# Hybrid streaming encoder layer: x of main tiles 2 and 3 kept on chip in the opening, and the x loads two tiles ahead made to wait for a gated product

## The chip, the cores and the metric

The kernel runs on the 8 cores of one Trainium2 chip. Each core works on its own part of the sequence and on its own sample, and no core waits for another. The metric is the device time in microseconds (us) of the slowest core. The median of three runs of the kernel before is 1328.97 us (1324.84 to 1330.13).

## The reference, cut to what matters

```
u  = rms_norm(h, g_in) @ w_in            # 1024 -> 5376 columns: q, k, v of two mixers, 2 SiLU gates, 2 merge gates
oa = window attention (8 q heads, 2 kv heads, 2 chunks back);  ob = band attention (8 heads, 8 chunks back)
branch_a = (oa * silu(za)) @ w_o_win;    branch_b = (ob * silu(zb)) @ w_o_band
h  = h + (sigmoid(ga) * branch_a + sigmoid(gb) * branch_b) @ w_out
y  = h + sigmoid(rms_norm(h, g_ple) @ w_ple_gate) * (p @ w_ple)
```

Sequence 2 x 16384, model width 1024, chunks of 64, heads of 64. The weights are float32 in memory and bfloat16 on chip.

## The kernel before

Each core handles 37 tiles of 128 rows: 4 halo tiles (keys and values of the rows ahead of its own), 32 main tiles (`m[0]` to `m[31]`) and one sample tile. The position in the whole list is `li`, so `m[0]` is `tiles[4]` and `m[3]` is `tiles[7]`. A tile passes through three stages:

- `P` (`stage_P`) is the input projection. Its stationary operand is `xT`, the transposed x times `g_in`, in bfloat16. It is 84 matmul steps of 8 (x = sum of squares, q = queries, keys and values, z = the SiLU gates, g and h = the merge gates), written into one of five PSUM banks `psmm` each. `tg`, `zs`, `vb`, `qkn` are what is taken out of these banks by ScalarE (ACT) and VectorE (DVE).
- `A` (`stage_A`) is attention: scores `pss` (one buffer), `ET` = exp(scores), products `pso`, and the gated product, in which GpSimd (POOL) multiplies the attention output `ont` into `zs`. Its last piece for a tile is called `zs..B1`.
- `Z` (`stage_Z`) is the rest: `zs` is transposed into `actT`, then `W_ow` and `W_ob`, whose merged sum is `mbuf`; `mbuf` is transposed into `actT` for `W_out`, which is added onto the float32 x in `xb`; the sum is transposed again for `W_pg`, then `W_pl`, and `y` is stored from `xb`.

From main tile 3 on (`t["dmaT"]`) the transposes of `qkn`, `zs` and `mbuf` are DMA transposes, issued by SP (`dmaT`, L561), and ACT then scales `kaT` and `kbT`. Before that tile TensorE (PE) makes them through the identity matrix.

Two loads bring a tile's x in. `issue_loadT` (L472) loads transposed x into `xT` (two buffers) from a POOL queue, and POOL then multiplies it by `g_in`; this product is called the g_in product below. `issue_load` (L490) loads x itself into `xb` (three buffers) from SP. For the halo tiles and `m[0]` to `m[2]`, `make_xT` (L478) makes `xT` on chip from `xb` instead; `m[2]`'s goes into `mbuf`, and only its q and z parts read it there, since `mbuf` is wanted by `Z(m[0])`. The weights are loaded in the opening by POOL, one after another.

The order on each engine is not the order in which the stages are written. Every operation is noted with what it reads and writes (`S.ins`, `S.group`), and `reschedule` (L210) then orders each engine's list by its own estimates of durations and latencies, the operation that can start first going first. The estimate for a DMA transpose is the `lat_override` in `dmaT`. At run time each engine works through its list strictly in order and waits where an operand is not there.

Of the kernel before, what the change touches and what calls it, by code (L numbers as in the profile page):

```python
# [358 lines left out]
def build(NT, stage=9):  # L359
    nc = bass.Bass("TRN2", target_bir_lowering=False, dynamic_dma_scratch_size=4096)  # L360
    S = Sched()
    TPC = NT * 128
    RA_, RB_ = 3, 6
    NXB = 3
# [27 lines left out]
    def sb(name, shape, dt):  # L392
        return es.enter_context(nc.sbuf_tensor(name, list(shape), dt))
# [11 lines left out]
    gTin, gTple, gcol, hmask = cons[:, 0:8], cons[:, 8:16], cons[:, 16:20], cons[:, 20:24]  # L405
# [4 lines left out]
    xb = [xball[:, i, :] for i in range(NXB)]  # L410
    xT = [sb(f"xT{i}", [128, D], BF16) for i in range(NXT)]
    pT = [sb(f"pT{i}", [128, PLE], BF16) for i in range(2)]
    mbuf = sb("mbuf", [128, D], BF16)
# [4 lines left out]
    zs = [sb(f"zs{i}", [128, D], BF16) for i in range(2)]  # L418
# [5 lines left out]
    st = sb("st", [128, 232], F32)  # L424
# [10 lines left out]
    t1 = t1t[:]  # L435

    def bc3(ap2, n):
        k = ap2.shape[1]
        return ap2.unsqueeze(2).to_broadcast([128, k, n])

    def v3(ap2, inner):
        return ap2.rearrange("p (a b) -> p a b", b=inner)

    tiles = []
# [13 lines left out]
    def warr(nbytes):  # L458
        cumb[0] += nbytes
        return 4.0 + cumb[0] / 330e3  # L460

    early2 = [True]

    def xT_of(t):
        if t["kind"] == "halo":
            return ET[t["li"]][:], f"ET{t['li']}"
        if t["kind"] == "main" and t["n"] == 2 and early2[0]:
            return mbuf[:], "mbuf_e"
        ti = t["li"] % NXT
        return xT[ti][:], f"xT{ti}"  # L470

    def issue_loadT(t):  # L472
        ap_, res_ = xT_of(t)
        S.ins("pool", "dma_start", out=ap_, in_=t["xT"], w=[res_], dma=("ldT" + res_, 1), lat_override=5.0)
        S.ins("pool", "tensor_tensor", out=v3(ap_, 128), in0=v3(ap_, 128), in1=bc3(gTin, 128),
              op=ALU.mult, r=[res_, "gTin"], w=[res_], est=1.9)

    def make_xT(t):  # L478
        ap_, res_ = xT_of(t)
        bi = t["li"] % NXB  # L480
        cst, cres = next_scr()
        cst = cst.bitcast(BF16)
        S.ins("dve", "tensor_copy", out=cst, in_=xb[bi], r=[f"xb{bi}"], w=[cres], est=0.7)
        trx, trres = next_tr()
        S.group("pe", [("transpose", (trx[:, c * 128:(c + 1) * 128], cst[:, c * 128:(c + 1) * 128], ident[:]), {})
                       for c in range(8)], r=[cres, "ident"], w=[trres])
        S.ins("dve", "tensor_tensor", out=v3(ap_, 128), in0=v3(trx[:, 0:1024], 128), in1=bc3(gTin, 128),
              op=ALU.mult, r=[trres, "gTin"], w=[res_], est=1.25)

    def issue_load(t, early=False):  # L490
        bi = t["li"] % NXB
        S.ins("pool" if early else "sp", "dma_start", out=xb[bi], in_=t["x"], w=[f"xb{bi}"], dma=(f"lde{bi}" if early else f"ld{bi}", 1),
              lat_override=6.0, arr=warr(128 * D * 4) if early else 0.0)

    def issue_load3(i):
# [3 lines left out]
    def issue_pload(t):  # L499
        pi = t["li"] % 2  # L500
        S.ins("pool", "dma_start", out=pT[pi][:], in_=t["p"], w=[f"pT{pi}"], dma=(f"ldp{pi}", 1), lat_override=4.0)

    def wload(ri):
        c0_, c1_ = WPIECES[ri]
        S.ins("pool", "dma_start", out=W_in[ri].rearrange("p c n -> p (c n)"), in_=w_in[ri],
              w=[f"W_in_r{ri}"], dma=(f"w_in_r{ri}", 1), lat_override=5.0, arr=warr(D * (c1_ - c0_) * 4))

    def wload_rows(dst, src, nm, c0_, c1_):
        S.ins("pool", "dma_start", out=dst[:, c0_:c1_, :].rearrange("p c n -> p (c n)"),
              in_=src[:, c0_ * D:c1_ * D],  # L510
              w=[f"{nm}{c}" for c in range(c0_, c1_)], dma=(f"w_{nm}{c0_}", 1), lat_override=5.0,
              arr=warr((c1_ - c0_) * 128 * D * 4))
# [7 lines left out]
          dma=("c_cons", 1), arr=6.0)  # L520
# [10 lines left out]
    for col in (1, 3):  # L531
# [3 lines left out]
          r=["gkwb"], w=["gkwb"])  # L535
    S.ins("dve", "tensor_scalar", out=gkbb, in0=gkbb, scalar1=8.0, scalar2=None, op0=ALU.mult,
          r=["gkbb"], w=["gkbb"])
# [4 lines left out]
    def next_tr():  # L542
        bank, res = next_mm()
        return bank.bitcast(BF16), res

    def inproj_ct(t, col0, ncols):
        bank, bres_ = next_mm()
        xa, xares = xT_of(t)
        ri = WPIECES.index((col0, col0 + ncols))
        for g0 in range(0, 8, INPROJ_SPLIT):  # L550
            calls = []
            for c in range(g0, g0 + INPROJ_SPLIT):
                calls.append(("matmul", (bank[:, 0:ncols], xa[:, c * 128:(c + 1) * 128], W_in[ri][:, c, :]),
# [4 lines left out]
    def next_scr():  # L558
        return S.valloc(SCR)

    def dmaT(dst, src, sres, dres):  # L561
        S.ins("sp", "dma_start_transpose", out=v3(dst, 128) if dst.shape[1] > 128 else dst, in_=src, r=sres, w=dres,
              dma=("tr_" + dres[0], 1), lat_override=1.4)

    def qknorm(t, bank, bres, c0, nh, dst, dst_res, sscol, kvf_ap=None, gtab=None, permute=False, kvres="kvf_b"):
        w = 64 * nh
# [28 lines left out]
    def stage_P(t, parts="xqzgh"):  # L595
        kind = t["kind"]
        vt = t["vt"]
        bi = t["li"] % NXB
        X, xres = xb[bi], f"xb{bi}"
        par = t["li"] % 2  # L600
        p4 = t["li"] % 4
        o = 58 * p4
# [10 lines left out]
        def p_x():  # L613
            S.boost = P_BOOST
            dmp, dres = next_scr()
            S.ins("act", "activation", out=dmp.bitcast(BF16), in_=X[:], func=AF.Square, accum_out=st[:, o + 52:o + 53],
                  r=[xres], w=[dres, f"st_xs{p4}"], est=1.25)
            S.ins("dve", "tensor_scalar", out=st[:, o + 52:o + 53], in0=st[:, o + 52:o + 53], scalar1=1.0 / 1024.0,
                  scalar2=EPS, op0=ALU.mult, op1=ALU.add, r=[f"st_xs{p4}"], w=[f"st_xs{p4}"])
            S.ins("dve", "tensor_tensor", out=st[:, o + 53:o + 56], in0=st[:, o + 52:o + 53].to_broadcast([128, 3]),  # L620
                  in1=xcon[:], op=ALU.mult, r=[f"st_xs{p4}", "xcon"], w=[xr])
            S.ins("pool", "tensor_tensor", out=st[:, o + 56:o + 58], in0=st[:, o + 53:o + 55], in1=mhalf[:, 0:2],
                  op=ALU.pow, r=[xr, "mhalf"], w=[rxr])
            S.boost = 0
# [56 lines left out]
        if "x" in parts:  # L681
            p_x()
# [251 lines left out]
    def pg_fold():  # L934
        for c in range(8):
            S.ins("dve", "tensor_scalar", out=W_pg[:, c, :], in0=W_pg[:, c, :], scalar1=gTple[:, c:c + 1],
                  scalar2=None, op0=ALU.mult, r=["gTple", f"W_pg{c}"], w=[f"W_pg{c}"], est=0.37)
# [5 lines left out]
    def P(t, parts="xqzgh"):  # L943
        S.cur = ("P", t["li"])
        stage_P(t, parts)

    def A(t):
        S.cur = ("A", t["li"])
        for _ in stage_A(t):
            pass  # L950

    def Z(t, part=2):
        S.cur = ("Z", t["li"])
        stage_Z(t, part)

    m = mains
    for i in range(3):
        make_xT(halos[i])
# [8 lines left out]
    S.ins("pool", "dma_start", out=stage[:, 0:2304], in_=tabd, w=SB_ + SA_, dma=("c_tb", 1), lat_override=5.0,  # L967
          arr=warr(128 * 2304 * 4))
    make_xT(halos[3])
    make_xT(m[0])  # L970
    make_xT(m[1])
    P(halos[1], "q")
    P(halos[2], "q")
    P(halos[3], "x")
    issue_load(tiles[6], True)
    P(halos[3], "q")
    P(m[0], "x")
    P(m[1], "x")
    for ri in range(5, len(WPIECES)):
        wload(ri)  # L980
    wload_rows(W_ow, w_ow, "W_ow", 0, 4)
    wload_rows(W_ob, w_ob, "W_ob", 0, 4)
    wload_rows(W_out, w_out, "W_out", 0, 4)
# [18 lines left out]
    P(m[1], "g")  # L1002
    P(m[0], "h")
    P(m[1], "h")
    A(m[2])
    early2[0] = False
    issue_loadT(tiles[6])
    issue_loadT(tiles[7])
    pg_fold()
    Z(m[0], 1)  # L1010
    P(m[2], "gh")
    issue_load(tiles[7])
    issue_pload(m[2])
    Z(m[1])
    issue_load(tiles[8])
    P(m[3])
    issue_loadT(tiles[8])
    issue_pload(m[3])
    A(m[3])
    Z(m[2])  # L1020
# [3 lines left out]
    porder = mains + [samp]  # L1024
    for k in range(4, len(porder)):
        t = porder[k]
        P(t)
        issue_pload(t)
        if t is samp:
            S.cur = ("C", t["li"])  # L1030
            for _ in stage_C():
                pass
        A(t)
        if k + 2 < len(porder):
            issue_loadT(porder[k + 2])
        Z(t)
        if k + 2 < len(porder):
            issue_load(porder[k + 2])

    dma_keys = sorted({o.dma[0] for s_ in S.streams.values() for o in s_ if o.dma is not None})  # L1040
    sems = {e: es.enter_context(nc.semaphore(f"s_{e}")) for e in Sched.ENGS}
# [112 lines left out]
```

How the kernel before makes its waits and increments, by code:

```python
    def emit_stream(self, eng, e):  # L316
        seen = {}
        for o in self.streams[eng]:
            waits = {}
            for d in o.deps:
                if d.dma is None and d.eng == eng:
                    if eng == "pe" or not SAME_ENGINE_SYNC:
                        continue
                k = id(d.sem)
                if seen.get(k, -1) >= d.val:
                    continue
                if k not in waits or waits[k][1] < d.val:
                    waits[k] = (d.sem, d.val)
            wl = list(waits.values())
            for sem, val in wl:
                seen[id(sem)] = val
            hook = None
            if ATTACH_WAIT and wl and o.dma is None:
                s0, v0 = wl.pop()
                hook = (lambda inst, s0=s0, v0=v0: inst._wait_ge(s0, v0))
            for sem, val in wl:
                e.wait_ge(sem, val)
            res = o.fn(e, hook)
            if o.dma is not None:
                lst = res if isinstance(res, (list, tuple)) else [res]
                assert len(lst) == o.dma[1], (len(lst), o.dma)
                for i_ in lst:
                    i_.then_inc(o.sem, 16)
            elif o.signal:
                last = res[-1] if isinstance(res, (list, tuple)) else res
                last.then_inc(o.sem, 1)
# [717 lines left out]
        @block.sync  # L1064
        def _(e):
            S.emit_stream("sp", e)
            for k, tot in S.dma_tot.items():
                e.wait_ge(dsems[k], tot)
```

## Time and profile before

| | |
|---|---|
| median of three runs | 1328.97 us |
| profiled execution, device time | 1318.02 us |
| its span, slowest core (7) | 1316.2 us |
| spans of the eight cores | 1305.3 to 1316.2 us |
| PE busy | 1191.4 us (91%) |
| DVE, ACT, POOL busy | 55%, 49%, 36% |
| mean granted TensorE clock, core 7 | 0.971 |

All rows below are of core 7. Times are from the start of its span. The profiled execution is 11 us faster than the median of the other three runs, so a sum made on its rows is a difference, to be taken off the median.

### The profile page before, as it was taken

To read this page: it belongs to the slowest core of one execution; us is meant where nothing else is said; L and a number is where in the kernel's file an instruction comes from. 1 tells how busy PE (TensorE), PEld (TensorE's weight loads), DVE (VectorE), ACT (ScalarE), POOL (GpSimd) and SP (SyncE) were. 2 spreads that over 40 slices of the span, in tenths; PEclk is the share of its full clock that TensorE was granted. 3 is DMA by queue.
4 is the path that set the end of the run, shared out by engine and by line. 5 is a ranking of instruction groups with operands and counts; after the bars stand their busy time and mean duration, and the time that the engine had idled before them with its cause. 6 is when DMAs were issued, how large, how long until landed. Compare 5 with 4: busy or idle time off the path is not lost.

```text
span 1316.2 us, 22131 instructions; the slowest of 8 cores (1305.3 to 1316.2 us)
## 1 busy us (share of the span) xinstructions
PE 1191.4 (91%) x8230; PEld 573.3 (44%) x8230; DVE 726.8 (55%) x1665; ACT 649.6 (49%) x992; POOL 468.6 (36%) x520
## 2 busy tenths in 40 slices
PE   4893999999989899999999999999999999799975
PEld 2451444444444444444444444444444444344432
DVE  3761656665655455655555555555556566367533
ACT  2772355545554445545455554545555555255441
POOL 4731233333333233333333332333333334134500
PEclk9897999999999999999999999999999999899977
DMA  9999123333333333333333333333333333543420
GB/s 193 196 168 159 43 55 72 69 78 77 72 54 67 72 72 80 72 72 80 72 64 67 70 74 77 77 75 79 68 76 80 71 64 84 127 96 92 69 42 9
DMA packets 175451, 108.04 MB, mean 82 GB/s; under 512 B 154096, under 2 KB 159344, under 8 KB 172880
## 3 DMA queue, kind: packets, MB, share of 16 engines
q1 hardware_dynamic: 157664, 72.51, 22.8%
q0 software_dynamic: 17680, 34.12, 16.8%
q8 instruction: 65, 1.06, 0.3%
q14 instruction: 42, 0.34, 0.1%
HBM read 81.09 MB, written 21.50 MB: 78 GB/s over the span
## 4 chain that ended last, share of the span: by engine, by line
PE 74%; DMA 15%; DVE 4%; ACT 3%; issue 2%; SPq 1%; POOL 1%; DVEq 0%; ACTq 0%; POOLq 0%
PE psmm L200 65%; DMA actT<-mbuf 8%; PE pss L200 4%; PE pso L200 4%; DMA actT<-zs 3%; DMA xT<-xmT 2%; ACT ET L190 1%; DMA xb<-xe 1%; SPq L190 1%; DVE xb L190 1%; DVE mbuf L190 1%; DMA identb<-ident 1%; DVE psmm L190 1%; DVE ET L190 1%; ACT scr L190 0%
## 5 line engine op out<-in xcount | busy, mean ns | idle before, releaser
L200 PE MATMUL psmm<-W_in,xT 128*128 128x512 bf16 (+1 forms) x2848 | 644.2, 371 | 22.0 <-POOL xT L190 21.4
L200 PEld LDWEIGHTS psmm<-W_in,xT 128*128 128x128 bf16 x2848 | 258.3, 98 | 288.9 <-POOL xT L190 21.6
L190 ACT ACTIVATE ET<-pss 128x1024 bf16<-128x1024 f32 x220 | 224.6, 1021 | 202.8 <-PE pss L200 192.2
L190 POOL TENSOR_TENSOR st<-st,mhalf 128x8 f32<-128x8 f32 (+1 forms) x174 | 219.4, 1266 | 188.8 <-DVE st L190 187.5
L190 POOL TENSOR_TENSOR zs<-ont,zs 128x256 bf16<-128x256 f32 x132 | 89.9, 681 | 180.0 <-DVE ont L190 93.1
L190 ACT ACTIVATE tg<-psmm,st 128x512 bf16<-128x512 f32 x132 | 90.4, 686 | 128.5 <-PE psmm L200 128.4
L200 PE MATMUL psmm<-W_out,actT 128*128 128x512 bf16 x528 | 127.3, 388 | 21.2 <-DMA actT<-mbuf 19.7
L190 DVE SCALAR_TENSOR_TENSOR xb<-psmm,xb 128x512 f32<-128x512 f32 x132 | 90.6, 686 | 96.4 <-PE psmm L200 96.0
L200 PE MATMUL psmm<-W_pg,actT 128*128 128x512 bf16 x528 | 125.8, 384 | 6.2 <-DMA actT<-mbuf 4.2
L190 DVE SCALAR_TENSOR_TENSOR psmm<-tg,psmm 128x512 f32<-128x512 bf16 x66 | 45.5, 691 | 103.4 <-PE psmm L200 103.4
L190 POOL DMA_DIRECT2D xT<-xmT x30 | 18.4, 614 | 222.4 <-PE pss L200 194.7
L190 POOL TENSOR_TENSOR xT<-xT,cons_s 128x1024 bf16<-128x1024 bf16 x31 | 59.2, 1911 | 106.0 <-DMA xT<-xmT 103.2
L190 DVE TENSOR_TENSOR qkn<-psmm,st 128x512 bf16<-128x512 f32 (+1 forms) x137 | 80.3, 587 | 26.1 <-POOL st L190 23.0
L190 DVE TENSOR_REDUCE st<-scr 128x8 f32<-128x512 f32 (+1 forms) x137 | 78.3, 573 | 29.4 <-ACT scr L190 28.9
L200 PEld LDWEIGHTS psmm<-W_out,actT 128*128 128x128 bf16 x528 | 49.9, 99 | 90.5 <-DMA actT<-mbuf 29.6
L190 ACT ACTIVATE scr<-psmm,st 128x512 f32<-128x512 f32 x66 | 45.3, 687 | 75.7 <-PE psmm L200 62.7
L200 PEld LDWEIGHTS pso<-vb,ET 128*128 128x128 bf16 x1320 | 63.2, 99 | 42.0 <-DVE ont L190 3.4
L200 PE MATMUL psmm<-W_ob,actT 128*128 128x512 bf16 x264 | 67.7, 401 | 13.6 <-DMA actT<-zs 12.9
L190 ACT ACTIVATE scr<-psmm 128x512 f32<-128x512 f32 (+1 forms) x137 | 68.1, 517 | 22.2 <-PE psmm L200 19.1
L200 PEld LDWEIGHTS psmm<-W_pg,actT 128*128 128x128 bf16 x528 | 49.7, 99 | 67.2 <-ACT t1t L190 4.7
L200 PE MATMUL pss<-qbT,kbT 64*128 64x128 bf16 x1320 | 66.1, 220 | 12.8 <-ACT ET L190 12.7
L190 DVE TENSOR_TENSOR ET<-ET,tabAs 128x1024 bf16<-128x1024 bf16 x66 | 47.1, 713 | 48.5 <-ACT ET L190 47.6
(99 smaller groups left out, 1246.4 us busy)
## 6 DMA issues: line engine op xcount, KB each, us to landing
y<-xb SPq DMA_DIRECT2D x32, 512.0 KB, 2.8
xb<-xm SPq DMA_DIRECT2D x29, 512.0 KB, 3.8
W_in<-w_in POOLq DMA_DIRECT2D x10, 1024.0 KB, 27.4
xT<-xmT POOLq DMA_DIRECT2D x30, 256.0 KB, 4.4
xb<-xe POOLq DMA_DIRECT2D x2, 1536.0 KB, 12.6
pT<-pmT POOLq DMA_DIRECT2D x32, 64.0 KB, 2.5
W_out<-w_out POOLq DMA_DIRECT2D x2, 1024.0 KB, 62.5
W_pg<-w_pg POOLq DMA_DIRECT2D x2, 1024.0 KB, 59.6
```

The lines of the kernel that those rows point to most:

```text
L190: inst = getattr(e, method)(*[_res(a_) for a_ in args], **{k_: _res(a_) for k_, a_ in kw.items()})
L200: last = getattr(e, m)(*[_res(a_) for a_ in a], **{k_: _res(a_) for k_, a_ in k.items()})
```

## The change

Four edits. (1) x of `m[3]` is loaded into the scratch tile `t1t` in the opening, ahead of `W_ow` in POOL's queue. Its `xT` is made on chip from there, its sum of squares is read from there, and its q part is moved ahead of `A(m[2])`'s end. (2) `m[2]`'s `xT` is copied from `mbuf` to `xT0` by DVE (0.42 us by the planner's own estimate) for its g and h parts. The two loads from memory with their g_in products fall away. (3) From then on, the g_in product for the tile two ahead, and the x load two ahead, also name the tile's last gated product as something they read, so they wait for it; the load of transposed x itself does not. (4) The planner's latency of a DMA transpose goes from 1.4 to 1.9 us.

```diff
+LAT_T = 1.9
-    def issue_loadT(t):
+    def issue_loadT(t, behind=()):
         S.ins("pool", "dma_start", out=ap_, in_=t["xT"], w=[res_], dma=("ldT" + res_, 1), lat_override=5.0)
         S.ins("pool", "tensor_tensor", out=v3(ap_, 128), in0=v3(ap_, 128), in1=bc3(gTin, 128),
-              op=ALU.mult, r=[res_, "gTin"], w=[res_], est=1.9)
+              op=ALU.mult, r=[res_, "gTin"] + list(behind), w=[res_], est=1.9)
+    def gated(t):
+        return [f"zs{t['li'] % 2}B1"]
+    def X_of(t):
+        if t["kind"] == "main" and t["n"] == 3 and early3[0]:
+            return t1, ["t1_0", "t1_1"]
+        bi = t["li"] % NXB
+        return xb[bi], [f"xb{bi}"]
...
-              dma=("tr_" + dres[0], 1), lat_override=1.4)
+              dma=("tr_" + dres[0], 1), lat_override=LAT_T)
...
+    S.ins("pool", "dma_start", out=t1, in_=tiles[7]["x"], w=["t1_0", "t1_1"], dma=("ld_t1", 1), lat_override=5.0,
+          arr=warr(128 * D * 4))
     wload_rows(W_ow, w_ow, "W_ow", 0, 4)
...
+    early2[0] = False
+    S.ins("dve", "tensor_copy", out=xT[0][:], in_=mbuf[:], r=["mbuf_e"], w=["xT0"], est=0.42)
+    make_xT(m[3])
+    P(m[3], "x")
+    early3[0] = False
     A(m[2])
-    early2[0] = False
-    issue_loadT(tiles[6])
-    issue_loadT(tiles[7])
+    P(m[3], "q")
...
-            issue_loadT(porder[k + 2])
+            issue_loadT(porder[k + 2], gated(t))
+            issue_load(porder[k + 2], behind=gated(t))
         Z(t)
-        if k + 2 < len(porder):
-            issue_load(porder[k + 2])
```

**The opening, PE.** These rows are what PE has in its list from `W_ow` of `m[0]` on (the digits are buffer numbers; `W_in7` on is the g and h part). Before:

```order
L200 MATMUL psmm2<-W_ob,actT 128x512 x4
L200 MATMUL pso0<-va,ET4 128x65 x4
L200 MATMUL psmm1<-W_ob,actT 128x512 x4
L200 MATMUL pss0<-qbT0,kbT 128x128 x8
L200 MATMUL psmm0<-W_in7,xT0 128x512 x2
L200 MATMUL pso0<-va,ET0 128x65 x4
L200 MATMUL psmm0<-W_in7,xT0 128x512 x2
L200 MATMUL psmm3<-identb,mbuf 128x128 x4
```

Now:

```order
L201 MATMUL psmm1<-W_in4,xT1 128x512 x2
L201 MATMUL pso0<-va,ET4 128x65 x4
L201 MATMUL psmm1<-W_in4,xT1 128x512 x4
L201 MATMUL pss0<-qbT0,kbT 128x128 x8
L201 MATMUL psmm1<-W_in4,xT1 128x512 x2
L201 MATMUL pso0<-va,ET0 128x65 x4
L201 MATMUL psmm0<-W_in2,xT1 128x256 x8
L201 MATMUL psmm3<-W_in3,xT1 128x512 x2
```

Before, the first matmuls behind the scores read `xT0`, which is `m[2]` loaded from memory; now the q part of `m[3]` (`xT1`, made on chip) stands there, 32 matmuls of 512 columns and 8 of 256 in all, and `W_ob` comes after it.

**The opening, ACT.** These rows are ACT's list in the changed kernel, near the end of `A(m[2])`; in the kernel before, the two scalings of `m[3]` stand only behind `Z(m[0])`.

```order
L191 ACTIVATE ET<-pss 128x1024
L191 ACTIVATE kaT<-kaT,cons_s 128x128
L191 ACTIVATE tg<-psmm,st 128x512
L191 ACTIVATE kbT<-kbT,cons_s 128x512
L191 ACTIVATE tg<-psmm,st 128x512
L191 COPY actT<-psmm 128x512
```

The scalings of `kaT` and `kbT`, each of which needs a DMA transpose of `m[3]`, now stand ahead of two `tg` (the banks of `m[2]`'s g part) and of the copy of `actT` that `W_out` of `m[0]` reads.

**A middle tile, PE.** From `pso` x20 (the last attention products of a tile) to `W_out`, the same in every tile from `m[4]` to near the end. Before:

```order
L200 MATMUL pso<-vb,ET 128x65 x20
L200 MATMUL psmm<-W_in,xT 128x512 x30
L200 MATMUL psmm<-W_ob,actT 128x512 x8
L200 MATMUL psmm<-W_in,xT 128x512 x10
L200 MATMUL pss<-qaT,kaT 128x512 x2
L200 MATMUL psmm<-W_in,xT 128x512 x6
L200 MATMUL psmm<-W_out,actT 128x512 x16
```

Now:

```order
L201 MATMUL pso<-vb,ET 128x65 x20
L201 MATMUL psmm<-W_in,xT 128x512 x24
L201 MATMUL psmm<-W_ob,actT 128x512 x8
L201 MATMUL pss<-qaT,kaT 128x512 x2
L201 MATMUL psmm<-W_in,xT 128x512 x8
L201 MATMUL pss<-qaT,kaT 128x512 x2
L201 MATMUL psmm<-W_in,xT 128x256 x4
L201 MATMUL pso<-va,ET 128x65 x4
L201 MATMUL psmm<-W_in,xT 128x256 x4
L201 MATMUL psmm<-W_in,xT 128x512 x4
L201 MATMUL psmm<-W_out,actT 128x512 x16
```

In both, the tile ahead ends its `W_in` in the block next to `W_ob`: before with the first 10 behind `W_ob` (the 6 that follow are the next tile's q), now with the 24 ahead of it. The load of transposed x for the tile two ahead, which needs that buffer, can start there.

## Rows read from the trace of the kernel before

**Rows 1.** Windows: us, then busy of PE, PEld, DVE, ACT, POOL; clock, DMA, GB/s.
```profile
111.00:133.00 22.00, 0.62 (x9) 0.24 (x6) 0.90 (x2) 1.11 (x1) 2.27 (x2) 0.61 0.85 142
274.00:462.00 188.00, 175.54 (x1189) 83.11 (x1188) 105.42 (x237) 92.55 (x140) 64.56 (x69) 0.98 0.34 70
462.00:1072.00 610.00, 584.14 (x4080) 279.79 (x4079) 346.25 (x817) 317.57 (x476) 221.67 (x238) 1.00 0.34 73
375.00:380.00 5.00, 5.00 (x23) 2.28 (x24) 1.81 (x3) 1.03 (x2) 1.70 (x1) 0.66 0.00 0
```

**Rows 2.** Timeline of PE around the long gap: start, us, work, idle before.
```profile
110.89 0.40 PE L200 MATMUL pss<-qbT,kbT 64*128 64x128 bf16 x8
132.67 1.03 PE L200 MATMUL psmm<-W_in,xT 128*128 128x512 bf16 x2 [21.38 <-POOL xT L190]
136.46 0.60 PE L200 MATMUL psmm<-W_in,xT 128*128 128x512 bf16 x2
```

**Rows 3.** Timeline of POOL, the same stretch and the weight loads ahead.
```profile
67.84 0.59 POOL L190 DMA_DIRECT2D W_pg<-w_pg  x1 [2.90 <-ACT tabAs L190]
68.43 0.54 POOL L190 DMA_DIRECT2D W_pl<-w_pl  x1
103.61 0.64 POOL L190 DMA_DIRECT2D xT<-xmT  x1 [1.13 <-PE psmm L200]
130.73 3.74 POOL L190 TENSOR_TENSOR xT<-xT,cons_s 128x1024 bf16<-128x1024 bf16 x2 [23.06 <-DMA xT<-xmT]
```

**Rows 4.** DMA issues of windows 67:68.2 and 68.2:69: count, KB, us to landing.
```profile
W_pg<-w_pg POOLq DMA_DIRECT2D x1, 1024.0 KB, 58.7
W_pl<-w_pl POOLq DMA_DIRECT2D x1, 512.0 KB, 60.9
```

**Rows 5.** DMA queues: window 60:130, then 600:606 (two transposes).
```profile
q0 software_dynamic: 1873, 11.63, 100.2%
q1 hardware_dynamic: 1088, 0.26, 21.3%
```

**Rows 6.** Timeline of PE, a middle tile.
```profile
612.67 0.40 PE L200 MATMUL pss<-qbT,kbT 64*128 64x128 bf16 x8 [0.58 <-ACT ET L190]
613.00 1.90 PE L200 MATMUL psmm<-W_ow,actT 128*128 128x512 bf16 x8
625.53 1.89 PE L200 MATMUL psmm<-W_ob,actT 128*128 128x512 bf16 x8
627.26 2.32 PE L200 MATMUL psmm<-W_in,xT 128*128 128x512 bf16 x10
631.25 1.89 PE L200 MATMUL psmm<-W_out,actT 128*128 128x512 bf16 x8
634.77 1.90 PE L200 MATMUL psmm<-W_out,actT 128*128 128x512 bf16 x8 [1.63 <-DMA actT<-mbuf]
```

**Rows 7.** Chain that ended last, same tile and an earlier one.
```profile
628.59 1.37 SPq L190
630.16 4.57 DMA actT<-mbuf
446.63 5.85 DMA actT<-mbuf
```

**Rows 8.** Timeline of POOL, same tile.
```profile
630.14 0.62 POOL L190 DMA_DIRECT2D xT<-xmT  x1 [8.15 <-PE pss L200]
```

**Rows 9.** Waits of PE in window 274:1072: total us, times, longest.
```profile
PE psmm L200 <- DMA actT<-mbuf: 21.4, 25, 2.5
PE pss L200 <- ACT ET L190: 11.2, 20, 0.6
```

**Rows 10.** DMA issues of windows 596:640 (first two) and 322:325.
```profile
actT<-mbuf SPq DMA_TRANSPOSE x6, 2.4
xT<-xmT POOLq DMA_DIRECT2D x1, 256.0 KB, 4.1
kbT<-qkn SPq DMA_TRANSPOSE x1, 3.3
```

More of the change, by code:

```diff
@@ L462, in build @@
     early2 = [True]
+    early3 = [True]
     def xT_of(t):
@@ L475, in issue_loadT @@
         S.ins("pool", "tensor_tensor", out=v3(ap_, 128), in0=v3(ap_, 128), in1=bc3(gTin, 128),
-              op=ALU.mult, r=[res_, "gTin"], w=[res_], est=1.9)
+              op=ALU.mult, r=[res_, "gTin"] + list(behind), w=[res_], est=1.9)
[6 more added lines that the diff above has]
+        return xb[bi], [f"xb{bi}"]
     def make_xT(t):
         ap_, res_ = xT_of(t)
-        bi = t["li"] % NXB
+        src_, sres_ = X_of(t)
         cst, cres = next_scr()
         cst = cst.bitcast(BF16)
-        S.ins("dve", "tensor_copy", out=cst, in_=xb[bi], r=[f"xb{bi}"], w=[cres], est=0.7)
+        S.ins("dve", "tensor_copy", out=cst, in_=src_, r=sres_, w=[cres], est=0.7)
         trx, trres = next_tr()
@@ L488, in make_xT, with issue_load @@
               op=ALU.mult, r=[trres, "gTin"], w=[res_], est=1.25)
-    def issue_load(t, early=False):
+    def issue_load(t, early=False, behind=()):
         bi = t["li"] % NXB
-        S.ins("pool" if early else "sp", "dma_start", out=xb[bi], in_=t["x"], w=[f"xb{bi}"], dma=(f"lde{bi}" if early else f"ld{bi}", 1),
+        S.ins("pool" if early else "sp", "dma_start", out=xb[bi], in_=t["x"], r=list(behind), w=[f"xb{bi}"], dma=(f"lde{bi}" if early else f"ld{bi}", 1),
               lat_override=6.0, arr=warr(128 * D * 4) if early else 0.0)
@@ L615, in p_x @@
             dmp, dres = next_scr()
-            S.ins("act", "activation", out=dmp.bitcast(BF16), in_=X[:], func=AF.Square, accum_out=st[:, o + 52:o + 53],
-                  r=[xres], w=[dres, f"st_xs{p4}"], est=1.25)
+            src_, sres_ = X_of(t)
+            S.ins("act", "activation", out=dmp.bitcast(BF16), in_=src_, func=AF.Square, accum_out=st[:, o + 52:o + 53],
+                  r=sres_, w=[dres, f"st_xs{p4}"], est=1.25)
             S.ins("dve", "tensor_scalar", out=st[:, o + 52:o + 53], in0=st[:, o + 52:o + 53], scalar1=1.0 / 1024.0,
@@ L1011, in build @@
     P(m[2], "gh")
+    issue_loadT(tiles[8])
     issue_load(tiles[7])
@@ L1015, in build @@
     issue_load(tiles[8])
-    P(m[3])
-    issue_loadT(tiles[8])
+    P(m[3], "zgh")
     issue_pload(m[3])
```

## The prediction

> **What bounds the kernel now.** The page comes first: PE is busy 91% of the span, the next engine 55%. So time is won where PE stands idle, runs at half clock, or is held up, and nowhere else. I then cut the span into stages with the windows [rows 1]. Three losses stand out.
>
> The largest is one gap in the opening. PE stops behind the scores at 110.89 and goes on at 132.67; 21.38 us of it are idle, ended by POOL on `xT` [rows 2]. POOL had issued the load of `m[2]`'s transposed x at 103.61 and waited 23.06 us for it [rows 3]. The load is small, but it stood in the same queue behind the weights: the last `W_pg` piece, issued at 67.84, landed 58.7 us later, at 126.5, and `W_pl`, issued at 68.43, at 129.3 [rows 3, 4]. That queue alone kept the 16 DMA engines 100% busy from 60 to 130 [rows 5]. After the gap PE is slow too: two matmuls of 512 columns take 1.03 us at 132.67 and 0.60 at 136.46 [rows 2], and the granted clock over 111 to 133 is 0.61 [rows 1]. Half of its full 2.4 GHz from 132.67 to about 136 costs 1.7 us. The gap is worth 21.4 + 1.7 = 23.1 us.
>
> The second is small and repeats. From 274 to 1072 PE is idle 12.5 + 25.9 = 38.3 us [rows 1]. Of these, 21.4 us in 25 waits are for a DMA transpose of `mbuf`, 11.2 us in 20 waits for the exp that frees `pss` [rows 9]. One tile shows how. `W_ob` starts at 625.53 and ends at 627.26; the transpose of `mbuf`'s first half is issued at 628.59, that of the second at 630.16, and the second lands after 4.57 us [rows 6, 7], where an undisturbed one takes 2.4 [rows 10]. In the same moment, 630.14, POOL issues the load of `xT` [rows 8], which takes 4.1 us [rows 10]. `W_out`'s second half, which needs that transpose, waits 1.63 us [rows 6].
>
> The third follows from the second: in the early tiles the wait is longer (5.85 us for a transpose at 446.63 [rows 7]) and the clock drops behind it (0.66 from 375 to 380 [rows 1]). Over the 188 us from 274 to 462 it is 0.98, so 3.8 us are lost [rows 1].
>
> **The opening, step by step.** The two loads and g_in products fall away; nothing in PE's list up to `W_out` of `m[0]` comes from the weight queue late. What is added is 8 transposes on PE (0.4 us), two casts or copies and a product on DVE, which was idle nearly the whole gap (0.90 us busy in 22 [rows 1]), and one load of 512 KB. In bytes it is half a `W_pg` piece. The queue moved 11.63 MB in 70 us [rows 5], so the load puts the weights behind it back by at most 3.1 us. x needs no cast and its source bytes are a quarter of those of a weight piece, which by 6.1 us for such a piece would be 1.5. I take 2: `W_pl` lands at 131.3, the last `W_pg` at 128.5. PE wants `W_pg` only after 133, so this hides.
>
> How far does PE get? From `W_ow` on, PE's list has 68 matmuls of 512 columns before the first bank that must wait for ACT's `tg`. At 1.73 us for 8 [rows 6] that is 14.7 us, with six groups of `pss` at 0.33 (612.67 to 613.00 [rows 6]) and some 2 us of small products 18.7. `W_ow` started at about 106.8, so PE has work until 126.5, where before it stopped at 111.2.
>
> There the new wait sits. ACT reaches the scaling of `kaT` at about 121. It needs a DMA transpose of `m[3]`'s keys, issued between 115 and 119, when the weights still fill all DMA engines. No row shows a transpose under such a load. From below: 2.4 us [rows 10], no wait. The nearest row is the transpose that met one small load and landed half a microsecond behind that load's landing (630.16 + 4.57 = 634.73, against 630.14 + 4.1 = 634.2 [rows 7, 8, 10]). Carried over, the first transpose lands at 131.3 + 0.5 = 131.8, and the three behind it some 1.3 us apart, as those of `mbuf` are issued (628.59 and 630.16), so `kbT` at 135. Then come its scaling, one `tg` and the `actT` copy, 0.7 us each: `W_out` at about 137 where 128.3 was possible. I take this upper value, since it is nearest to its row, less the part that overlaps: 7 us idle, and 1.7 us for the half clock behind it. Queued behind the waiting scaling are the two `tg` that free PE's banks and the copy for `W_out`; so PE waits, not ACT alone.
>
> The Trainium skill, "DMA: Bandwidth & Descriptors", section "Queues, rings and completion order", says that each DMA engine takes turns between queues, a packet at a time, which speaks against putting transposes here. One transpose is 544 packets, 34 for each engine, and a weight packet occupied an engine 0.60 us [rows 5]; by turns that is 20 us for the first transpose, longer than the weights last, and the rest run clear behind them. By the rule `W_out` starts some 1.5 us earlier than by the row, and the sum would be 1284 in place of 1286.
>
> Sum for the opening: 23.1 - 7 - 1.7 = 14.4 us gained; 23 if the transposes run clear, 8 if they hold until 140.
>
> **The middle tiles, step by step.** Work on PE is the same. Three things move. First, the load of `xT` can start when the tile ahead has ended its `W_in`: 10 matmuls behind `W_ob` before, now the 24 that end where `W_ob` begins, so 3.9 us earlier against `W_ob`'s end. It is issued about 1.5 us ahead of that end and lands about 2.6 us behind it. The second transpose of `mbuf`, issued 2.9 us behind it, no longer meets it. Second, between `W_ob` and `W_out` stood 16 matmuls and a pair of `pss`, 3.8 us; now 12 matmuls, 8 halves, two pairs and four `pso`, 4.25 us. The first half, issued 1.33 us behind `W_ob`'s end, lands at 3.75 if it takes 2.4; up to 3.0 it costs nothing. Third, the two `pss` groups with 2 matmuls between them, where PE waited 0.58 us, now have 10.
>
> The g_in product takes 3.74 us on POOL for its two instructions [rows 3]. It no longer follows its load at once, so POOL does not stand waiting for 4 us. It now waits for the gated product, which is the instruction just ahead of it in POOL's list, so that wait costs nothing; behind it is the next `xT` load, still in time by the 5 us of `W_in` work. The x load is queued on SP behind the last `zs` transpose instead of ahead of it; behind it are the `mbuf` transposes, some 4 us later. Its 512 KB land within the next 4 to 5 us, beside the `xT` load.
>
> Worth: of 21.4 us I take 17, of 11.2 us 9, of the lost clock 3: 29 us. Ends: nothing, if the first half of `mbuf` meets the loads instead; 38 + 4 = 42 if every wait goes.
>
> **Sum.** 14.4 + 29 = 43 us. 1328.97 - 43 = 1286 us; against the profiled execution 1318.02 - 43 = 1275.
>
> **The rivals.** *The collision only moves* (0.20). The x load and the `xT` load are now both under way when `mbuf`'s first half is issued. A transpose issued 1.9 us behind an x load took 3.3 us [rows 10]; behind two loads I estimate 4.0. At that the first half stalls PE about 1 us in each of 28 tiles, which gives 28 of the 29 back: 1328.97 - 14.4 - 1 = 1314. Against it: the load is ahead by 2.8 us instead of level.
>
> *The transposes of `m[3]` run clear* (0.16): all of 23.1 in the opening, so 1277. For it: other queues' packets are let in between. Against it: the row of 4.57 us.
>
> *Little changes* (0.09): the opening gives only 8, and in each of 28 tiles the new order makes PE wait 0.3 us longer than before, for the exp ahead of its scores or for `actT`, which takes the 8 back: 1329. The planner's higher latency speaks against it, since it puts more work ahead of each use.
>
> *Slower* (0.10): the first half of `mbuf` is held until both loads have landed. At 4.6 us it stalls PE 1.6 us a tile, 28 times, which is all of the 43; from there on it decides. At 5.2 us (5.85 was seen [rows 7]) it is 2.2 us a tile, 61 us against 43, and clock drops on top of it would only add: 1347.
>
> **How the numbers follow.** My forecast has 0.45, with its own range of 1274 to 1300. The rivals with a gain reach from 1277 to 1314. To hold 8 in 10, I leave out "slower" and "little changes": 1266 (all 23 and all 42 would be 1264) to 1317. A measurement of this kernel tells some 0.5%, 6.6 us, from no change. Faster by more than that: 0.45 + 0.20 + 0.16, 0.81; within it 0.09; slower 0.10.
>
> **What would show it.** Right: no idle time of PE before the g part of `m[2]`; a PE gap of 5 to 9 us that starts near 126 and ends on ACT, whose scaling of `kaT` or `kbT` waits for its DMA; transposes of `m[3]` that land at 131 or later; in the middle tiles, `mbuf` waits near 4 us in total instead of 21.4, the second half's transpose at 2.4, `xT` issued before `W_ob` ends; no waits of `pss` for ACT beyond 2 us. Wrong: transposes of 3 us at 118 (then faster), or a first-half transpose over 3 us in most tiles (then slower), or a tile that still takes over 35.5 us between its `W_pg` starts.

## The result, and the profile after

The changed kernel takes 1265.71 us in the median (1264.76 to 1266.89, 4 runs). The kernel before took 1326.9 us (1323.02 to 1330.13, 4 runs). The ratio is 0.954, with a 95% interval of 0.951 to 0.957. The forecast was 1286 us, with a range from 1266 to 1317. So the direction was right, and the gain was 61 to 63 us where 43 were forecast; the time lies 0.3 us under the lower end of the range. Runs in which one die ran at a lower clock are left out of every ratio and range here.

The profiled execution of the changed kernel took 1266.89 us; its slowest core is 5, with a span of 1265.3 us. Its windows, as in [rows 1] (us, busy of PE, PEld, DVE, ACT, POOL, then granted clock, DMA share, GB/s):

```profile
111.00:133.00 22.00, 17.28 (x166) 8.85 (x164) 14.45 (x39) 8.79 (x12) 9.33 (x9) 1.00 1.04 157
133.00:140.00 7.00, 4.01 (x13) 1.77 (x14) 0.00 (x0) 2.95 (x6) 0.00 (x0) 0.51 0.38 37
274.00:462.00 188.00, 184.71 (x1276) 88.53 (x1275) 109.47 (x252) 98.37 (x148) 71.74 (x74) 0.99 0.37 75
462.00:1072.00 610.00, 603.35 (x4237) 290.57 (x4235) 368.52 (x856) 328.49 (x496) 241.58 (x251) 1.00 0.37 76
```

Between 111 and 133 PE is busy 17.28 us instead of 0.62. From 274 to 1072 it is idle 3.3 + 6.6 = 9.9 us instead of 38.3. The waits of PE in that stretch, as in [rows 9] (total us, times, longest):

```profile
PE psmm L201 <- DMA actT<-mbuf: 9.3, 10, 2.2
PE psmm L201 <- DMA actT<-zs: 0.5, 1, 0.5
```

The waits for the exp that frees `pss` (11.2 us before) are gone altogether. Those for `mbuf` fell from 21.4 to 9.3.

The opening has one gap left. Timeline of PE, then of ACT:

```profile
127.89 0.39 PE L201 MATMUL psmm<-identb,mbuf 128*128 128x128 bf16 x4
135.99 3.60 PE L201 MATMUL psmm<-W_in,xT 128*128 128x512 bf16 x8 [7.71 <-ACT tg L191]
```

```profile
134.96 0.40 ACT L191 ACTIVATE kaT<-kaT,cons_s 128x128 bf16<-128x128 bf16 x1 [11.79 <-DMA kaT<-qkn]
135.27 0.67 ACT L191 ACTIVATE tg<-psmm,st 128x512 bf16<-128x512 f32 x1
```

The chain that ended last shows the same wait from the other side, and the issues of windows 69:70.1 and 118.5:127 give the latencies (us from issue to landing):

```profile
120.60 14.34 DMA kaT<-qkn
134.94 0.02 issue
134.96 0.40 ACT kaT L191
```

```profile
W_pg<-w_pg POOLq DMA_DIRECT2D x1, 1024.0 KB, 62.1
W_pl<-w_pl POOLq DMA_DIRECT2D x1, 512.0 KB, 64.1
...
qaT<-qkn SPq DMA_TRANSPOSE x1, 15.6
kaT<-qkn SPq DMA_TRANSPOSE x1, 14.3
qbT<-qkn SPq DMA_TRANSPOSE x1, 12.8
kbT<-qkn SPq DMA_TRANSPOSE x1, 9.2
```

`W_pl` was issued at 70.01, so it landed at 134.1. The first transpose of `m[3]`, issued at 119.1, landed at 134.7, 0.6 us behind it, and the other three by 135.7. PE's gap ends on ACT, whose list stood at the scaling of `kaT`.

A middle tile, timeline of PE and then of POOL:

```profile
624.75 5.34 PE L201 MATMUL psmm<-W_in,xT 128*128 128x512 bf16 x24
629.93 1.89 PE L201 MATMUL psmm<-W_ob,actT 128*128 128x512 bf16 x8
...
636.10 3.62 PE L201 MATMUL psmm<-W_out,actT 128*128 128x512 bf16 x16
```

```profile
626.68 1.90 POOL L191 TENSOR_TENSOR xT<-xT,cons_s 128x1024 bf16<-128x1024 bf16 x1
630.66 0.59 POOL L191 DMA_DIRECT2D xT<-xmT  x1 [2.08 <-PE psmm L201]
```

The load of `xT` is issued 1.0 us before `W_ob` ends (before: 2.9 us behind its end [rows 6, 8]), and the g_in product runs directly behind the gated product. `W_out` starts without a wait, all 16 matmuls in one piece.

### The profile page after: what moved, and what is told of

Read it like the earlier page. It is cut to its first block, busy times and chain, and to the rows that moved or that the text cites. A ratio compares the mean times of both kernels' runs of the same rounds, so it can differ in the third digit from the quotient of the medians.

```text
span 1265.3 us, 22145 instructions; the slowest of 8 cores (1258.8 to 1265.3 us)
## 1 busy us (share of the span) xinstructions
PE 1186.2 (94%) x8238; PEld 572.1 (45%) x8238; DVE 729.5 (58%) x1668; ACT 648.0 (51%) x992; POOL 474.5 (38%) x517
## 4 chain that ended last, share of the span: by engine, by line
PE 76%; DMA 11%; DVE 5%; POOL 3%; issue 2%; SPq 1%; ACT 1%; DVEq 0%; ACTq 0%; POOLq 0%
PE psmm L201 67%; DMA actT<-mbuf 5%; PE pss L201 5%; PE pso L201 4%; DMA actT<-zs 3%; POOL st L191 2%; DMA xb<-xe 1%; SPq L191 1%; DMA kaT<-qkn 1%; DVE xb L191 1%; DVE psmm L191 1%; DVE mbuf L191 1%; DMA identb<-ident 1%; DVE qkn L191 1%; POOL zs L191 1%
## 5 line engine op out<-in xcount | busy, mean ns | idle before, releaser
L201 PEld LDWEIGHTS psmm<-W_in,xT 128*128 128x128 bf16 x2848 | 254.1, 98 | 271.3 <-issue 15.7
L191 POOL TENSOR_TENSOR st<-st,mhalf 128x8 f32<-128x8 f32 (+1 forms) x174 | 225.7, 1309 | 205.3 <-DVE st L191 204.3
L201 PE MATMUL psmm<-W_out,actT 128*128 128x512 bf16 x528 | 124.1, 387 | 8.4 <-DMA actT<-mbuf 7.6
L201 PE MATMUL psmm<-W_pg,actT 128*128 128x512 bf16 x528 | 123.2, 387 | 5.5 <-DMA actT<-mbuf 4.3
L191 DVE TENSOR_TENSOR qkn<-psmm,st 128x512 bf16<-128x512 f32 (+1 forms) x137 | 82.9, 606 | 77.9 <-POOL st L191 75.8
L191 DVE SCALAR_TENSOR_TENSOR psmm<-t1t,psmm 128x512 f32<-128x512 f32 x66 | 42.9, 692 | 69.8 <-PE psmm L201 69.8
L191 ACT ACTIVATE t1t<-psmm,stq 128x512 f32<-128x512 f32 x66 | 45.4, 687 | 63.3 <-PE psmm L201 62.2
L201 PE MATMUL psmm<-W_ow,actT 128*128 128x512 bf16 x264 | 68.4, 387 | 3.2 <-DMA actT<-zs 2.1
L201 PE MATMUL pso<-vb,ET 128*128 128x65 bf16 x1320 | 67.8, 195 | 2.3 <-DVE ont L191 2.0
```

The lines of the kernel that those rows point to most:

```text
L191: inst = getattr(e, method)(*[_res(a_) for a_ in args], **{k_: _res(a_) for k_, a_ in kw.items()})
L201: last = getattr(e, m)(*[_res(a_) for a_ in a], **{k_: _res(a_) for k_, a_ in k.items()})
```

## Where the time went, by stage

To compare kernels whose orders differ, I cut each core's span at the first `W_pg` matmul of `m[0]`, `m[4]`, `m[9]` and `m[26]`, took the median over the eight cores for each piece, and took off what PE's list has to do in it at full rate (0.216 us for 512 columns, from the 1.73 us that 8 take [rows 6]; the small `pss` and `pso` matmuls at the pace at which their groups follow each other). What is left is lost time: idle, half clock, and matmuls that are not back to back. Worked out from the traces, in us; an entry is good to some 2 us, since it hangs on the rate taken for the small matmuls. The kernels are described in the next section:

| kernel (label) | opening, to `m[4]` | middle, `m[4]` to `m[26]` | tail | median span |
|---|---|---|---|---|
| before | 61.6 | 58.4 | 60.0 | 1312.7 |
| before, a second execution (before_again) | 64.1 | 61.8 | 56.5 | 1316.1 |
| changed | 46.6 | 25.9 | 57.0 | 1261.8 |
| latency number alone, edit (4) (lat_only) | 64.3 | 43.9 | 54.0 | 1293.9 |
| gate alone, edit (3) (gate_only) | 64.0 | 97.7 | 56.2 | 1353.1 |
| opening alone, edits (1) and (2) (open_only) | 49.7 | 57.4 | 58.5 | 1299.2 |
| no DMA transposes: before_pe | 65.0 | 41.5 | 51.8 | 1348.0 |
| no DMA transposes: gate_pe | 64.1 | 32.7 | 45.7 | 1332.1 |
| no DMA transposes: prod_pe | 63.7 | 37.9 | 48.0 | 1339.8 |
| no DMA transposes: open_pe | 36.6 | 23.1 | 46.2 | 1297.2 |
| no DMA transposes: after_pe | 35.3 | 29.8 | 45.4 | 1300.7 |
| no DMA transposes: m2_pe | 61.1 | 41.0 | 51.1 | 1342.9 |
| no DMA transposes: m2g_pe | 40.8 | 23.1 | 47.6 | 1302.0 |

The change took 15.0 us off the opening, 32.5 off the middle and 3.0 off the tail. The two executions of the kernel before differ by 2.5, 3.4 and 3.5 us in these, so the tail's 3.0 is no gain that can be told.

## The experiments

The theory after the result was this: times in the middle hang on the place of two loads (x by SP, `xT` by POOL) against the transposes of `zs` and `mbuf`, and the planner's latency number (edit 4) and the gate (edit 3) set these places together. The first rival was that the latency number alone made the middle gain; the second, that the gate alone did.

### Each part alone

`lat_only` changes one number of the kernel before:

```diff
+LAT_T = 1.9
...
-              dma=("tr_" + dres[0], 1), lat_override=1.4)
+              dma=("tr_" + dres[0], 1), lat_override=LAT_T)
```

> The kernel before with one number changed: the planner's latency of a DMA transpose is 1.9 us in place of 1.4. No opening change, no wait for the gated product. Its middle tiles now have the order in which W_in of the tile ahead ends with 24 matmuls ahead of W_ob, as in the changed kernel. Theory A (the middle gain is the order, and the order comes from this number): the mbuf waits from 274 to 1072 fall from 21 us to under 8, the opening gap stays at 21, and the time is about 1326.9 - 32 = 1295 us (1288 to 1304). Rival B (the x loads must be held and moved ahead of the transposes too): mbuf waits stay above 14 us, time 1312 to 1322.

Measured: ratio 0.979 (0.975 to 0.983), some 27 us of 1326.9. The time is in theory A's range, but the `mbuf` waits are the rival's, so neither holds. The middle lost 14.5 us less than before, a little under half of the change's gain there. The tail lost 6.0 us less than in the first execution of the kernel before, but only 2.5 less than in the second, so no gain of the tail can be told. Waits of PE from 274 to 1072:

```profile
PE psmm L201 <- DMA actT<-mbuf: 16.5, 22, 1.8
```

The waits for the exp are gone, as in the changed kernel, but those for `mbuf` are not. One tile shows why: its `mbuf` transposes are issued from 619.29 on, and POOL issues the load in their midst.

```profile
619.29 3.80 SPq L191 DMA_TRANSPOSE actT<-mbuf  x2
```

```profile
620.84 0.59 POOL L191 DMA_DIRECT2D xT<-xmT  x1 [7.94 <-PE pss L201]
```

```profile
xT<-xmT POOLq DMA_DIRECT2D x1, 256.0 KB, 4.6
actT<-mbuf SPq DMA_TRANSPOSE x2, 4.8
```

In this kernel PE still has 10 matmuls of `W_in` of the tile ahead behind `W_ob`, so `xT` becomes free for the load only there. I had written that its order would be that of the changed kernel; it is not, so the run tests the number and not that order.

`gate_only` has edit (3) alone:

```diff
-            issue_loadT(porder[k + 2])
+            issue_loadT(porder[k + 2], gated(t))
+            issue_load(porder[k + 2], behind=gated(t))
         Z(t)
-        if k + 2 < len(porder):
-            issue_load(porder[k + 2])
```

> The kernel before with only the x load moved ahead of the tile's Z stage and both it and the g_in product made to wait for the tile's last gated product; latency number 1.4, old opening. Theory A (the order makes the gain): the middle order stays that of before, so nothing is gained, 1327 us (1320 to 1333), mbuf waits near 20 us. Rival B (the gate itself takes the loads out of the way of the transposes): mbuf waits under 10 us, 1302 to 1315.

Measured: ratio 1.030 (1.025 to 1.034), some 40 us slower. I had expected nothing or a gain. PE's list in the middle is that of the kernel before, row for row. Waits of PE from 274 to 1072:

```profile
PE psmm L201 <- DMA actT<-zs: 40.3, 26, 2.1
PE psmm L201 <- DMA actT<-mbuf: 28.0, 24, 4.1
PE pss L201 <- ACT ET L191: 11.8, 21, 0.6
```

For `zs` it was 2.3 us before. Timeline of SP's queue in one tile, and the issues of window 641:645:

```profile
643.18 0.45 SPq L191 DMA_DIRECT2D xb<-xm  x1
643.79 1.17 SPq L191 DMA_TRANSPOSE actT<-zs  x1
```

```profile
xb<-xm SPq DMA_DIRECT2D x1, 512.0 KB, 4.4
kbT<-qkn SPq DMA_TRANSPOSE x1, 2.4
actT<-zs SPq DMA_TRANSPOSE x1, 4.4
```

The gated x load became issuable at the same moment as the `zs` transpose, since both wait for the gated product, and the planner put it ahead. The transpose then took 4.4 us instead of 2.4 and landed half a microsecond behind the load (648.2 against 647.6), and `W_ob` waited 1.73 us. It is so in every tile from 274 to 1072: over the eight cores 168 `zs` transposes stand directly behind an x load, and they took 4.13 us in the mean. In the changed kernel the same two stand the other way round in all 185 cases, and its `zs` transposes that stand ahead of an x load took 2.47 us:

```profile
626.78 1.18 SPq L191 DMA_TRANSPOSE actT<-zs  x1
628.06 0.51 SPq L191 DMA_DIRECT2D xb<-xm  x1
```

So the same edit costs 39 us of the middle beside the old latency number, and does not beside the new one with the new opening. That the place on SP is the cause rests on these latencies and on PE's unchanged list. ACT's and POOL's lists differ a little too, and a kernel in which these two alone are exchanged has no result. Why the planner orders them so in each case I did not trace.

`open_only` has edits (1) and (2), of which this is the core:

```diff
+    make_xT(m[3])
+    P(m[3], "x")
     A(m[2])
-    issue_loadT(tiles[6])
-    issue_loadT(tiles[7])
+    P(m[3], "q")
```

> The kernel before with only the new opening (x of m[3] in the scratch tile, transposed x of m[2] copied on chip, q part of m[3] ahead). Both theories: the gap of 21.4 us behind the scores becomes one of 6 to 8 us that ends on ACT's scaling of the keys of m[3], whose DMA transposes land with the last weight near 135. The W_pg start of m[4] comes 10 to 14 us earlier, and the time is 1313 to 1318 us, if the rest stays as it is.

Measured: ratio 0.988 (0.983 to 0.994), some 15 us faster (1311.9 us in the median, 1.1 under the range that I gave). The gap is there and ends as expected:

```profile
135.19 3.53 PE L201 MATMUL psmm<-W_in,xT 128*128 128x512 bf16 x8 [7.72 <-ACT tg L191]
```

The three parts alone come to -27, +40 and -15, in sum -2 us; together they give -61. The parts can't be priced one by one and added. Which two of them make the difference is not shown.

`before_again` has no edit:

> The same instructions as the kernel before, in the same order, for a second profiled execution of it. The first one took 1318.0 us where the median is 1326.9. If the 9 us lie in the waits for transposes, their sum is 9 us higher than the 21.4 + 14.7 us of the first; if they lie in the opening, the first gap is longer than 21.4 us; if in the clock, the mean granted clock is under 0.971.

Measured: 1326.1 us, 8 us more than the first profiled execution. The second one's weights came later: `W_pl` landed at 131.7 in the median of its cores against 129.4, and PE's first gap was 24.0 us on the slowest core. Its slowest core has one tile of nearly 45 us where the others of that core take mostly 35 to 38, with a wait of 3.37 us for `zs` and one of 2.88 for `mbuf`, and a clock of 0.66 and 0.68 behind them. The mean clock of that core is 0.970. The first execution has such a tile too (43 us), but on core 4, which was not the slowest. `mbuf` and `zs` waits together came to 24.8 us against 23.7 on the slowest cores, so their sum does not explain the 8 us. How the 8 us divide between the opening and such tiles stays open.

Four kernels that would decide between the readings have no result, only an expectation written ahead: the changed kernel with the x load moved directly ahead of the `zs` transpose on SP (1304 us if that place decides, under 1275 if not), `gate_only` with the two the other way round (1330, or above 1350), the changed kernel without edit (4) (1357, or 1280 to 1300), and without edits (1) and (2) (1279, or 1300). One in which ACT scales the keys of `m[3]` later was not tried either. All the kernels that follow have no DMA transposes, so the cost of a collision is seen in them by its absence.

### The same edits without DMA transposes

In `before_pe` PE makes all transposes; it is the base of the rest:

```diff
-        t["dmaT"] = t["kind"] == "main" and t["n"] >= 3
+        t["dmaT"] = False
```

> The kernel before with every transpose of qkn, zs and mbuf made by PE and copied out by ACT and DVE, also from main tile 3 on; no DMA transpose is left. The planner's latency number then touches nothing. It adds 29 transposes of 128 columns, 1.6 us of PE, in each of 29 tiles, and takes away the 21.4 us of mbuf waits and the 17 of zs: 1327 + 46 - 38 = 1335 us (1315 to 1360). It is the base for the three beside it.

Measured: 1352.66 us (1351.79 to 1353.27), ratio to the kernel before 1.021 (1.016 to 1.025). In place of the `mbuf` and `zs` waits it has, from 274 to 1072, waits for the part of the exp that DVE finishes:

```profile
PE pso L200 <- DVE ET L190: 22.9, 21, 1.7
```

What stands out is the agreement: its four runs lie within 1.5 us, while the kernel before ran from 1321.0 to 1331.6 on the same chip; and its eight cores need 634.5 to 634.6 us for the 17 tiles from `m[9]` to `m[26]`, against 607.3 to 615.7 before.

`gate_pe` has edit (3) on top, the diff of `gate_only`:

> The same with the x load moved ahead of the Z stage and it and the g_in product gated, the edit that cost 43 us in the kernel with DMA transposes. Theory P (the cost was the x load's 512 KB beside the zs transpose): no transpose is left to be delayed, so the cost is gone, within 7 us of the base without the gate. Rival Q (the cost is POOL's or ACT's changed order): 30 us and more above the base.

Measured: 1335.9 us (1335.19 to 1336.72), 17 us under its base. The cost of the gate is gone, as the reading by the collision has it, but the test is not a clean one: PE's list in the middle is no longer that of the base, as it was in `gate_only`. I had said within 7 us. The waits for DVE's part of the exp are gone, and 12.3 us of others have come:

```profile
PE pss L201 <- ACT ET L191: 12.3, 11, 1.1
PE psmm L201 <- ACT actT L191: 2.9, 11, 0.3
```

`prod_pe` has the gated product, but the x load as before:

```diff
-            issue_loadT(porder[k + 2])
+            issue_loadT(porder[k + 2], gated(t))
```

> The kernel without DMA transposes and with the g_in product alone made to wait for the gated product; the x load stays behind the Z stage. With product and x load together it was 1335.9, without either 1352.7. PE's order is here that of the kernel without either, but for 65 of 1480 rows. If the 17 us came from the order that the earlier x load gave PE (its waits for the exp that DVE finishes, 22.9 us, were gone), this one stays at 1352 (1345 to 1356). If they came from POOL being free of the product, 1336 (1330 to 1342).

Measured: 1343.22 us (1342.46 to 1344.5), between the two, so neither expectation holds: 9 of the 17 us come with the product, at PE and ACT lists that are in the middle those of the base, row for row. The other 7 come with the x load and the other list that goes with it.

`open_pe` has edits (1) and (2) alone, as `open_only`:

> The base without DMA transposes, with the new opening alone. Theory P (the 7.7 us gap left in the opening is DMA transposes of m[3]'s keys held by the weight queue until 135): the gap is absent, PE has under 3 us idle from 111 to 140, and the opening gains 20 us and more instead of 14: base minus 21 (minus 17 to minus 25). Rival (what is left of the gap is tg, the gates' banks and the order): a gap of 5 us and more stays, base minus 14.

Measured: 1301.1 us (1299.49 to 1302.62), 52 us under its base. The windows from 111 to 140 of the base and of this kernel:

```profile
111.00:140.00 29.00, 6.59 (x42) 2.95 (x42) 3.94 (x9) 3.32 (x5) 4.87 (x4) 0.60 0.72 120
```

```profile
111.00:140.00 29.00, 29.00 (x242) 15.08 (x242) 20.07 (x50) 17.66 (x27) 10.89 (x11) 1.00 0.72 117
```

PE is busy through all of the 29 us at full clock, so the gap of 7.7 us goes with the DMA transposes. In the table the opening gains 28.4 us here and 15.0 with DMA transposes. Another 18 us are in the middle, where the planner's order, set by what came before, has almost no wait for DVE's part of the exp any more (0.4 us), and 6 in the tail. I had not expected those.

`after_pe` has both, and so edits (1) to (3):

> Both edits without DMA transposes. Theory P: as the one with the opening alone, within 7 us, since the gate costs and gives nothing here. If the gate gives a gain of its own by moving loads (rival), it is 10 us and more under it.

Measured: 1306.65 us, 5.6 us above `open_pe`, within what was expected.

### Half of the opening

`m2_pe` is `before_pe` with half of the new opening: it keeps `m[2]` on chip and loads x of `m[3]` as before, behind the weights. Against the new opening:

```diff
-    make_xT(m[3])
-    P(m[3], "x")
     early3[0] = False
+    issue_loadT(tiles[7])
     A(m[2])
-    P(m[3], "q")
...
-    P(m[3], "zgh")
+    P(m[3])
```

> The kernel without DMA transposes and with only half of the new opening: transposed x of m[2] is copied from mbuf on chip, while x of m[3] is loaded behind the weights as before. Expected: PE goes on past the scores with the g and h parts of m[2], 32 matmuls, 6.9 us, W_ob, 1.7, and W_out, 3.5, so to about 123, then it needs W_pg, which lands near 126.5 to 131, and behind Z(m[0]) and Z(m[1]) x of m[3]. Theory P (m[2]'s half carries most of the gap): 12 us of the 22 are gone, 1352.7 - 12 - 2 = 1338 us (1330 to 1343), where both halves gave 1301. Rival (either half alone leaves POOL waiting and so PE): above 1348.

Measured: 1349.41 us, some 3 us under the base. The rival's number held, for this reason (timelines of PE and POOL):

```profile
135.25 0.60 PE L201 MATMUL pso<-vb,ET 128*128 128x65 bf16 x8 [17.56 <-POOL ET L191]
```

```profile
132.75 1.89 POOL L191 TENSOR_TENSOR xT<-xT,cons_s 128x1024 bf16<-128x1024 bf16 x1 [23.88 <-DMA xT<-xmT]
134.59 0.52 POOL L191 MEMSET ET<- 64x512 bf16 x1
```

PE does not need `m[3]` at 118. It needs the clearing of `ET` for `m[2]`, which stands on POOL behind a g_in product that has waited 23.88 us for its load.

`m2g_pe` moves that product behind the gated one:

```diff
-    issue_loadT(tiles[7])
     A(m[2])
+    issue_loadT(tiles[7], gated(m[2]))
```

> The kernel with m[2]'s half of the opening (1349.6 us), in which POOL stood 23.9 us on the g_in product of m[3] and the clearing of ET behind it in POOL's list held PE for 17.6 us. Here that product also names the last gated product of m[2] as read, so that it goes behind the clearing of ET and the gated products. Theory P (POOL's queue is what held PE): PE goes on from 118 until it wants W_pg, which lands near 131; 9 to 12 us of the 17.6 are gone, 1349.6 - 10 = 1339 us (1335 to 1343). Rival (PE would have stopped there anyway, for weights): no change, 1347 and more.

Measured: 1306.94 us, 42 us less. POOL now:

```profile
107.89 0.64 POOL L191 DMA_DIRECT2D xT<-xmT  x1 [2.56 <-PE pss L201]
113.38 0.51 POOL L191 MEMSET ET<- 64x512 bf16 x1 [4.86 <-ACT ET L191]
```

20.3 us are in the opening, twice what I expected, since PE finds enough other work until `W_pg`, for which it waits only 0.5 and 2.3 us; 18 are again in the middle, where its lists are those of `open_pe`, row for row. So without DMA transposes x of `m[3]` did not have to come early for most of the opening's gain: it was enough that nothing waited for it on POOL. With DMA transposes this has no run.

## Why the prediction was off

**The reference.** The step that failed is the one from the rows to the median. The largest part of the miss is here: "1328.97 - 43 = 1286 us; against the profiled execution 1318.02 - 43 = 1275". I made the sum on one execution and took it off the median, as if the 10.9 us between the two were a constant. They are none: the changed kernel's profiled execution is 1.2 us above its median. From profile to profile the gain is 1318.02 - 1266.89 = 51.1 us. So of the 63.3 us between 1328.97 and 1265.71, 12.2 are the reference, 43.4 the forecast and 7.7 terms that were too small. 1318.02 is under all other runs of the kernel before in this study (1320.96 to 1334.64). My reading is that the waits for late loads and colliding transposes differ from run to run, and that the change removes most of them, so that the slower executions gained more than the fast one whose rows I added up. The second execution fits it in part: it lost 5.9 us more in the opening and the middle, and 3.5 less in the tail. The kernels without DMA transposes that keep the 22 us gap spread by 1.5 to 2.0 us, so the transposes go with most of the spread. That they make all of the 10.9 us is not shown.

**The opening**, 14.4 us forecast, 15.0 measured (17.5 against the second execution). The steps held: ACT waits for `kaT`, the first transpose lands 0.6 us behind the last weight (0.5 forecast), the gap is 7.71 us (7), the clock behind it falls to 0.51 from 133 to 140. The times were less exact. PE works until 128.3, where 126.5 was forecast (by the forecast's own terms it is 106.8 + 18.7 = 125.5). The transposes are issued from 119.1 to 126.5, not from 115 to 119. `W_pl` landed at 133.2 in the median of the cores against 129.4 and 131.7 in the two executions before, 1.2 us of the difference to the first from a later issue; 2 us were forecast for the added load. The four transposes did not land 1.3 us apart but within 1.1 us together. `W_out` starts at 139.8, not at 137.

Whether the transposes are let in between the weights can be read from the packets of the two queues. In the changed kernel, window 124:129 (packets, MB, share of 16 engines):

```profile
q0 software_dynamic: 136, 0.78, 97.5%
q1 hardware_dynamic: 136, 0.03, 6.0%
```

The first packets of the transposes move at 124.1, 5.0 us behind the issue of the first. From there on packets of the weights and of the transposes move in equal numbers. The other seven cores show the same up to 129, from 91 against 82 to 170 against 167. That is the rule of the Trainium skill ("DMA: Bandwidth & Descriptors", "Queues, rings and completion order"), that engines take turns between queues, a packet at a time: the trace agrees. The prediction's 20 us for the first transpose by this rule are not tested, since the weights ended 15.0 us after its issue. Turns let little through: by 129 the four transposes had moved 136 packets, and one alone has 544. From 129 to 134, as the weight packets thin out, they moved 706. On each of the eight cores the first of them landed 0.55 to 0.59 us behind `W_pl`. Why even the first does not land ahead of it is not shown.

**The middle**, 29 us forecast, 32.5 measured. The sum is near, the terms are not. From `mbuf` 12.1 us came where 17 were forecast, because "The first half, issued 1.33 us behind `W_ob`'s end, lands at 3.75 if it takes 2.4" failed: over the eight cores it took 3.44 us in the mean, and the second half 2.86 instead of 2.4. Two terms led there. The load was to be issued 1.5 us ahead of `W_ob`'s end, but 2.9 us behind it before, less the 3.9 that it moves, is 1.0, which is what the tile above shows; so the load is ahead of the first half by 2.0 us and not by 2.8. And the nearest row, a transpose 1.9 us behind an x load that took 3.3, was used for the rival alone. So the rival of a moved collision was partly true. It cost 9.3 us in all and not 28, because `W_out` of that tile starts 4.4 us behind `W_ob`'s end, and the first half, issued 1.0 us behind that end in the median, has 3.4 us before anything waits. The sign that I gave for a slower kernel, a first half over 3 us in most tiles, was seen in 133 of 184 cases, and the kernel was faster: 3.0 us was too low a bound. From the exp came all 11.2 us where 9 were forecast, `zs` gave 1.8 and DVE 3.3, and the clock the rest.

**The parts.** I gave the gate's move of the x load no price (it was "queued on SP behind the last `zs` transpose instead of ahead of it", and nothing followed for the sum). The trace of the gate alone shows what hung on it: 40.3 us in 26 waits, with the x load one place ahead of that transpose. In the changed kernel it is behind, as I had read from the order, so the number came out right; but the risk, 40 us, was in none of my rivals. The rival "slower" named `mbuf`, not `zs`.

## What to carry to other kernels

Take a forecast's sum off the execution on whose rows it was made, and ask whether the waits that the change removes are those that make runs differ; then the median gains more than the fast execution. Where a list scheduler sets the order, read for each moved DMA what stands directly ahead of it and behind it on its queue: an x load directly ahead of a transpose went with 40 us of waits, and a product too early on POOL with 20 us of the opening. Don't price the parts of such a change apart: here they gave -27, +40 and -15 us alone, and -61 together.

## What the runs showed of the hardware

A DMA transpose of 128 x 512 takes 2.4 us undisturbed. What it takes beside a load depends on when it is issued. Over eight cores of six kernels with DMA transposes (both executions of the kernel before, the changed one, and the three single edits), between 274 and 1072:

| issued, against the issue of the load | count | mean latency, us |
|---|---|---|
| 2.0 us ahead of an `xT` load (256 KB, POOL) | 670 | 2.45 |
| 0.5 us ahead | 713 | 4.06 |
| at the same moment, within 0.25 us | 77 | 4.91 |
| 2.0 us behind | 160 | 3.39 |
| 3.5 us behind | 154 | 2.85 |
| 0.5 us behind an x load (512 KB, SP) | 168 | 4.13 |
| 4.0 us behind | 139 | 2.44 |

A transpose that is already under way for 2 us is not held up (2.45 us). One issued behind the load landed behind it: 0.5 us in the median of the 168 beside an x load, 1.0 us in that of the 160 issued 2.0 us behind an `xT` load. One issued 0.5 us ahead landed 0.9 us ahead of the load in the median, though it took 4.06 us.

Against a backlog of 15 us the first transpose also landed just behind: four issued from 119.1 to 126.5 landed between 134.7 and 135.7, behind a last weight at 134.1, after their packets had moved in equal numbers with those of the weights from 124 to 129 (136 and 136).
